# Spreading the bfloat16 weight stores over three visits, and four changes of order around a causal convolution

**Trace summary.** One profiled execution on the slowest core, in us unless ns is written; L12 is line 12 of the kernel. 1 busy time (PEld: TensorE's weight loads), 2 busy tenths in 40 slices (PEclk: granted clock), 3 DMA queues, 4 the chain that ended last, 5 costly groups with the idle time before them and its releaser, 6 DMA issues. The chain is left out here.

```text
span 6784.1 us, 95627 instructions; the slowest of 8 cores (6750.2 to 6784.1 us)
## 1 busy us (share of the span) xinstructions
PE 5967.9 (88%) x31961; PEld 3016.1 (44%) x31961; DVE 2226.1 (33%) x2804; ACT 1882.8 (28%) x2932; POOL 1056.1 (16%) x935
## 2 busy tenths in 40 slices
PE   5875988979879998997999899799998775999999
PEld 2342433354444444544444354544437553444444
DVE  2122121562231246323123632222265664222221
ACT  1112111631221245112123611221272664111211
POOL 4433232220221010113001011201100001000000
PEclk8987998999989999998999999899999998999999
DMA  7955766884453345445223432522236664655654
GB/s 179 241 156 151 218 175 177 211 240 121 149 149 118 120 148 163 140 130 156 77 73 109 128 117 80 158 85 69 88 122 187 190 186 137 200 178 177 209 163 136
DMA packets 847628, 1019.64 MB, mean 150 GB/s; under 512 B 206113, under 2 KB 694951, under 8 KB 836914
## 3 DMA queue, kind: packets, MB, share of 16 engines
q1 hardware_dynamic: 788594, 942.74, 47.2%
q10 hardware_dynamic: 58560, 70.79, 3.1%
HBM read 773.24 MB, written 240.12 MB: 149 GB/s over the span
## 5 line engine op out<-in xcount | busy, mean ns | idle before, releaser
L818 PE MATMUL bank<-p_h,p_slotA 128*128 128x512 bf16 x15360 | 3454.6, 383 | 136.6 <-DVE p_h L805 75.0
L818 PEld LDWEIGHTS bank<-p_h,p_slotA 128*128 128x128 bf16 x15360 | 1503.5, 98 | 2040.3 <-issue 313.6
L849 PE MATMUL bank<-p_G,p_slotB 128*128 128x512 bf16 x5632 | 1253.4, 385 | 96.4 <-POOL p_slotB L326 96.4
L840 DVE TENSOR_TENSOR p_G<-bank,p_sg 128x512 bf16<-128x512 f32 x704 | 484.5, 691 | 1887.5 <-PE bank L818 1772.4
L838 ACT ACTIVATE p_sg<-bank 128x512 f32<-128x512 f32 x704 | 419.0, 597 | 1951.7 <-PE bank L818 1837.1
L776 POOL TENSOR_TENSOR p_acc<-p_acc,p_sq 128x512 f32<-128x512 f32 x336 | 425.5, 1266 | 3123.8 <-ACT p_sq L774 3117.7
L849 PEld LDWEIGHTS bank<-p_G,p_slotB 128*128 128x128 bf16 x5632 | 557.3, 99 | 787.3 <-issue 143.7
L1095 DVE SCALAR_TENSOR_TENSOR p_cbuf<-bank,qkcol,p_cbuf 128x512 bf16<-128x512 f32 x384 | 579.3, 1559 | 323.2 <-ACT p_cbuf L1081 256.9
L774 ACT ACTIVATE p_sq<-p_xT 128x512 f32<-128x512 f32 x336 | 210.9, 629 | 1258.4 <-DVE p_xT L851 848.4
L851 DVE SCALAR_TENSOR_TENSOR p_xT<-bank,p_xT 128x512 f32<-128x512 f32 x256 | 176.9, 691 | 1117.5 <-PE bank L849 1117.5
L1130 PE MATMUL bank<-p_slotA,p_h 128*128 128x256 bf16 x3072 | 355.6, 278 | 1.8 <-POOL p_slotA L326 1.8
(11 more groups left out here) (88 smaller groups left out, 3150.2 us busy)
## 6 DMA issues: line engine op xcount, KB each, us to landing
p_slotA<-wA SPq DMA_DIRECT2D x530, 512.0 KB, 3.9
p_slotB<-wB SPq DMA_DIRECT2D x136, 704.0 KB, 4.4
p_stageF<-ffn_w_in SPq DMA_DIRECT2D x352, 256.0 KB, 6.1
wA<-p_slotA SPq DMA_DIRECT2D x110, 512.0 KB, 7.7
qk_s<-p_cbuf SPq DMA_DIRECT2D x192, 256.0 KB, 3.4
p_cbuf<-dg_s SPq DMA_DIRECT2D x64, 576.0 KB, 4.3
p_stageF<-ffn_w_out SPq DMA_DIRECT2D x64, 512.0 KB, 6.0
p_slotB<-wB SPq DMA_DIRECT2D x120, 256.0 KB, 3.3
```

The costliest lines, as they stand in the source:

```text
L818: op("pe", lambda e, dc=dc: e.matmul(b.t[:, :], sv[:, dc, half * 128:(half + 1) * 128], h[:, dc, :], start=(dc == 0), stop=(dc == DC - 1)) ...
L840: op("dve", lambda e: e.tensor_tensor(out=self.G[gs][:, j, :], in0=bu.t[:, :], in1=self.sg[k][:, :], op=ALU.mult), reads=[bu.res, self.sg_ ...
L849: op("pe", lambda e, j=j: e.matmul(b.t[:, :], sv[:, j, :], self.G[gs][:, j, :], start=(j == 0), stop=(j == FC - 1)), reads=[sres, self.G_r ...
```

**Timings so far.**

| what | before |
|---|---|
| median of 3 runs | 6790.47 us (6788.64 to 6900.03) |
| profiled execution, its time | 6785.92 us |
| its span on the slowest core | 6784.1 us |
| cores of that execution | 6750.2 to 6784.1 us, mean granted TensorE clock 0.945 to 0.948 |
| TensorE busy | 5967.9 us (88%) |
| VectorE, ScalarE, GpSimd busy | 33%, 28%, 16% |
| GpSimd cast of a 128x1024 weight part (L326) | 1054 ns |
| GpSimd add of the statistics (L776) | 1266 ns |
| eviction of an FFN-out bank (L851), square of it (L774) | 691 ns, 629 ns |

**Computes.**

```python
def swiglu_ffn(h, w_in, w_out):                      # w_in 1024 x 5632, w_out 2816 x 1024
    gate, up = jnp.split(h @ w_in, 2, axis=-1)
    return (jax.nn.silu(gate) * up) @ w_out

def conformer_conv_module(h, w_pw1, b_pw1, w_dw, b_dw, norm_g, w_pw2, b_pw2):
    a, gate = jnp.split(h @ w_pw1 + b_pw1, 2, axis=-1)
    u = a * jax.nn.sigmoid(gate)
    u = depthwise_causal_conv(u, w_dw) + b_dw        # width 31
    u = jax.nn.silu(rmsnorm(u, norm_g))
    return u @ w_pw2 + b_pw2

for layer in range(2):
    x = x + 0.5 * swiglu_ffn(rmsnorm(x, norm_g[layer, 0]), ffn_w_in[layer, 0], ffn_w_out[layer, 0])
    h = rmsnorm(x, norm_g[layer, 1])
    x = x + (conformer_conv_module(h, ...) if layer == 0 else dilated_attention_mixer(h, w_qkv, ..., w_o))
    x = x + 0.5 * swiglu_ffn(rmsnorm(x, norm_g[layer, 2]), ffn_w_in[layer, 1], ffn_w_out[layer, 1])
```

**Modification.**

1. A weight block is stored as bfloat16 on its first, second or third visit, by its index modulo 3 (in rings A and B alike); before that it is loaded as float32 and cast again. A staging buffer is marked busy from its load to its cast.
2. The second pointwise weights are four blocks of ring A (256 columns each), held for both tiles, in place of two times eight blocks of ring B.
3. The halo columns of the convolution input are tracked by resources of their own and copied right before the convolution of the chunk; a chunk is convolved two steps after its pointwise product, not one.
4. The two transfers behind the convolution's normalisation are issued from ScalarE's queue, the second two steps behind the first; before, the second came from SyncE's queue at once.
5. x of the next pair is fetched at the 13th Q/K unit, not at the first V unit; the first two tiles are fetched ahead of the weights. The last Q/K tail is put inside the first V unit.

```diff
-NA = 132
+NA = 136
@@ WStream.issue
+        visits = K.visits[self.kind]
+        store = visits[idx] == idx % 3
...
             if last:
                 self.done.add(k)
-                K.flush_stores(1)
+                K.flush_stores(0)
+            if last and store:
                 c = K.next_cst()
                 K.pending_stores.append(lambda: pg.op("sp", lambda e: e.dma_start(out=scr[idx][:, 0:nel], in_=slot[:, 0:nel]),
                                                       reads=[sres], writes=[scr_res[idx]], chan=c))
         K.loads.append([0, finish])
         if last:
-            conv.add(idx)
+            visits[idx] += 1
+            if store:
+                conv.add(idx)
@@ blocked
-        return ws.plan[ws.filled] not in conv and len(self.loads) >= NST
+        return ws.plan[ws.filled] not in conv and self.busy[self.stage_i % NST]
@@ preconv
-                while self.loads:
+                while self.loads or self.busy[self.stage_i % NST] or self.busy[(self.stage_i + 1) % NST]:
                     yield
@@ plans of the rings
-                    planB += list(range(0, 8)) + 2 * list(range(32, 40))
+                    planA += list(range(132, 136))
+                    planB += list(range(0, 8))
...
+                self.fetch_x(0, 0)
+                self.fetch_x(1, 1)
                 self.wpump()
@@ up_read, halo_in
+    def halo_in(self, s, c):
+        op = self.pg.op
+        up = self.up[s]
+        alias = [self.ctab_res] + self.qst_res + self.sqh_res
         if s == 0:
             op("pool", lambda e: e.tensor_copy(out=up[:, 4 * c:4 * c + 4, 0:8], in_=self.halo[:, 4 * c:4 * c + 4, :]),
-               reads=[self.halo_res], writes=w)
+               reads=[self.halo_res], writes=[self.uh_res[s][c]] + alias)
         else:
             op("pool", lambda e: e.tensor_copy(out=up[:, 4 * c:4 * c + 4, 0:8], in_=self.up[0][:, 4 * c:4 * c + 4, 128:136]),
-               reads=[self.up_res_sb[0][c]], writes=w)
+               reads=[self.up_res_sb[0][c]], writes=[self.uh_res[s][c]] + alias)
@@ conv_pair
             for s in range(2):
+                self.halo_in(s, c)
+            for s in range(2):
                 self.conv_chunk(s, c, st[s])
...
-            if s == 1 and c >= 1:
-                conv(c - 1)
+            if s == 1 and c >= 2:
+                conv(c - 2)
         while late:
             late.popleft()()
+        conv(DC - 2)
         conv(DC - 1)
...
-        self.active = "A" if self.defer else "B"
...
-        self.active = "B"
+        held = []
         for s in range(2):
-            self.conv_out(s)
+            self.conv_out(s, held)
@@ conv_norm
-                op("sp", lambda e: e.dma_start(out=h[:, c, :], in_=self.hs_d[s][c]),
-                   reads=[self.hs_res[s][c]], writes=[h_res[c]], chan=self.hr_ch[s][c % 2])
+    def h_read(self, s, c, h, h_res):
+        self.pg.op(STQ, lambda e: e.dma_start(out=h[:, c, :], in_=self.hs_d[s][c]),
+                   reads=[self.hs_res[s][c]], writes=[h_res[c]], chan=self.hr_ch[c % 4])
@@ conv_out
-            slot, sres = self.wsB.acquire()
-            sv = slot[:, 0:DC * 128].rearrange("p (a c) -> p a c", c=128)
+            if dc % 2 == 0 and s == 0:
+                held.append(self.wsA.acquire())
+            slot, sres = held[dc // 2]
+            sv = slot[:, :].rearrange("p (a c) -> p a c", c=256)
@@ qkv_pair
+            if k == 12 and nxt:
+                self.fetch_x(s, i + 2 + s)
```

More of the change, by code:

```diff
@@ L254, in __init__ @@
         self.convB = set()
+        self.visits = {"A": collections.Counter(), "B": collections.Counter()}
         self.stage_i = 0
+        self.busy = [False] * NST
         self.conv_i = 0
@@ L276, in srcA @@
             return self.d_pw1, c * 128, D + c * 128
+        if idx >= 132:
+            return self.d_pw2, (idx - 132) * 256, (idx - 132) * 256 + 128
         if idx < 120:
@@ L303, in load_part @@
         self.stage_i += 1
+        assert not self.busy[s]
+        self.busy[s] = True
         st, stres, ch = self.stageF[s], self.stage_res[s], self.stage_ch[s]
@@ L326, in cast_part @@
         pg.op("pool", lambda e: e.tensor_copy(out=out, in_=st[:, 0:n]), reads=[stres], writes=[sres])
+        self.busy[s] = False
     def pick(self):
@@ L355, in wforce @@
             elif self.blocked(ws):
-                self.loads.popleft()[1]()
+                if self.loads:
+                    self.loads.popleft()[1]()
+                else:
+                    self.pump2()
             else:
@@ L382, in preconv @@
                 self.stage_i += 1
+                self.busy[d] = True
                 yield
@@ L392, in preconv @@
                    reads=[ores], writes=[sres], chan=self.stage_ch[d])
+                self.busy[s] = False
+                self.busy[d] = False
                 yield
@@ L647, in alloc_phase1 @@
         self.up_res_sb = [mkres(DC) for _ in range(2)]
+        self.uh_res = [mkres(DC) for _ in range(2)]
         self.ctabw = flat[:, NU:NU + 2304].bitcast(F32)
@@ L673, in alloc_phase1 @@
         self.up_ch = [[pg.chan(f"up{s}_{i}") for i in range(2)] for s in range(2)]
-        self.hp_ch = [[pg.chan(f"hp{s}_{i}") for i in range(2)] for s in range(2)]
-        self.hr_ch = [[pg.chan(f"hr{s}_{i}") for i in range(2)] for s in range(2)]
+        self.hp_ch = [pg.chan(f"hp{i}") for i in range(4)]
+        self.hr_ch = [pg.chan(f"hr{i}") for i in range(4)]
         self.halo = sbp("halo", [P, 32, 8], BF16)
@@ L705, in load_dg, with fetch_x @@
                    reads=[self.dgs_res[c]], writes=[self.dg_res[k]] + self.r2_res + self.vst_res, chan=self.dg_ch[k])
+    def fetch_x(self, s, i):
+        xtm = self.x_tm[s]
+        self.pg.op("sp", lambda e: e.dma_start(out=xtm, in_=self.d_x[i * T:(i + 1) * T, :].rearrange("(p b) d -> p b d", b=4)),
+                   writes=self.G_res[s], chan=self.ch_xin[s])
     def load_x(self, s, i):
@@ L710, in load_x @@
         gres = self.G_res[s]
-        op("sp", lambda e: e.dma_start(out=xtm, in_=self.d_x[i * T:(i + 1) * T, :].rearrange("(p b) d -> p b d", b=4)),
-           writes=gres, chan=self.ch_xin[s])
-        yield
         a = self.new_stat()
@@ L725, in load_x @@
             yield
-        self.pre[s] = yield from self.stat_close(a)
+        self.pre[s] = yield from self.stat_close(a, 2 if i > 1 else 0)
     def norm_x(self, s, hb):
@@ L920, in up_read @@
         up = self.up[s]
-        w = [self.up_res_sb[s][c], self.ctab_res] + self.qst_res + self.sqh_res
+        alias = [self.ctab_res] + self.qst_res + self.sqh_res
+        src = self.up_d[s][c].rearrange("(q k) (p m) -> (k p) q m", q=4, p=4)
+        op("sp", lambda e: e.dma_start(out=up[:, 4 * c:4 * c + 4, 8:136], in_=src),
+           reads=[self.up_res[s][c]], writes=[self.up_res_sb[s][c]] + alias, chan=self.up_ch[s][c % 2])
+    def halo_in(self, s, c):
+        op = self.pg.op
+        up = self.up[s]
+        alias = [self.ctab_res] + self.qst_res + self.sqh_res
         if s == 0:
             op("pool", lambda e: e.tensor_copy(out=up[:, 4 * c:4 * c + 4, 0:8], in_=self.halo[:, 4 * c:4 * c + 4, :]),
-               reads=[self.halo_res], writes=w)
+               reads=[self.halo_res], writes=[self.uh_res[s][c]] + alias)
         else:
             op("pool", lambda e: e.tensor_copy(out=up[:, 4 * c:4 * c + 4, 0:8], in_=self.up[0][:, 4 * c:4 * c + 4, 128:136]),
-               reads=[self.up_res_sb[0][c]], writes=w)
-        src = self.up_d[s][c].rearrange("(q k) (p m) -> (k p) q m", q=4, p=4)
-        op("sp", lambda e: e.dma_start(out=up[:, 4 * c:4 * c + 4, 8:136], in_=src),
-           reads=[self.up_res[s][c]], writes=w, chan=self.up_ch[s][c % 2])
+               reads=[self.up_res_sb[0][c]], writes=[self.uh_res[s][c]] + alias)
     def conv_chunk(self, s, c, a):
         op = self.pg.op
-        up, ur = self.up[s], self.up_res_sb[s][c]
+        up, ur, uh = self.up[s], self.up_res_sb[s][c], self.uh_res[s][c]
         b = self.bank()
@@ L942, in conv_chunk @@
                                                              up[:, 4 * c + q, 8 - l:136 - l], start=(l == 0), stop=(l == LAG - 1)),
-                   reads=[dres, ur], writes=[b.res], inc=(q == 3 and l == LAG - 1))
+                   reads=[dres, ur, uh], writes=[b.res], inc=(q == 3 and l == LAG - 1))
         cres = [self.G_res[s][2 * c], self.G_res[s][2 * c + 1]]
@@ L1023, in conv_norm, with run_late, h_write, conv_out @@
                reads=cres, writes=[self.up_res_sb[s][c]])
[L1024 to L1030, removed]
-                op("sp", lambda e: e.dma_start(out=h[:, c, :], in_=self.hs_d[s][c]),
-                   reads=[self.hs_res[s][c]], writes=[h_res[c]], chan=self.hr_ch[s][c % 2])
-            late.append(move)
-        while late:
-            late.popleft()()
-    def conv_out(self, s):
+            late.append((1, lambda c=c: self.h_write(s, c, up)))
+            late.append((3, lambda c=c: self.h_read(s, c, h, h_res)))
+            late = self.run_late(late, False)
```

(31 more changed lines are left out.)

**Outcome.** The edit cost 3.1% of the run time.

The changed kernel takes 6999.55 us (median of 4 runs) beside 6789.56 us: 1.031 times the kernel before, 95% interval 1.0287 to 1.0333. The profiled execution took 6994.19 us, with spans of 6967.3 to 6992.6 us on the eight cores and a mean granted clock of 0.933 to 0.936. In some executions, of either kernel, one die of the chip runs at a lower granted clock than the other, so the ratio goes by executions without that, and the times of the experiments are die times, the median span of the four cores of a die that ran undisturbed.

The account below looks back on a forecast made before the run. TensorE works in order and nearly every idle stretch in the four passes adds to the end. 305 us removed and 146 added make 159 less; it took 6640 us, the gain being partly clock, range 6560 to 6730.

Parts of the forecast that it names:

- The step that failed first: Convolution's input waits, four passes: 65 of 113 us saved by consuming a chunk later; last two chunks wait about 5 us each.
- The second cost: FFN-out weights cast again: ten waits return in the second pass, five in the third; 96 us, plus about 40 of clock.
- the other ring: Weight blocks stored on later visits are cast again there too: 10 us added, beside the FFN-out waits.
- The clock term of the convolution: Convolution stretches run at a granted clock down to 0.80; with fewer gaps about 70 us come back.
- The second pointwise weights in the FFN-in ring: Second pointwise product: holding its weights in that ring ends nearly all of 32.4 + 69.4 us of waits; 100 us saved.
- The earlier fetch of x: Waits for x: most of 55.5 us after the first pass and some of the start are saved; 55 us.
- Fewer stores in the first pass: First pass: storing fewer weight blocks there saves 15 us.
- the 305 that the prediction had as removed: Sum of all savings over the passes: convolution waits, second pointwise weights, x, fewer stores and convolution clock; 305 us.
- The prediction's way to the other side: Last phase: a third of 76 background conversion parts could be left; 25 of some 8 us, TensorE idle, give 6840 us.

**Why the prediction was wrong.**

The prediction said 6640 us, faster by 150, in the range 6560 to 6730; measured were 6999.55 us, slower by 210 (1.031, interval 1.029 to 1.033). Two costs made the outcome: halo copies that wait for transfers whose data they do not use, some 176 us, which the prediction did not see, and repeated casts of weights, some 143 us, which it did. Either alone would have left the kernel slower than before (1.010 and 1.005); without both it is faster (0.9815). These shares and the times of single alterations below go by die times, the median span of a die's four cores, by which the kernel before takes 6746 us and the changed one would take about 6955 (worked out from 1.031).

**The step that failed first: the halo copies.** The convolution waited 113 us for its input in the kernel before. The prediction took 65 of them as saved, since a chunk is consumed one step later, and priced the moved copy at about 5 us for the last two chunks of each pass, for the work that stands ahead of it on GpSimd. Measured, the convolution waits 243 us, 228 of them in 30 waits for the first of the two copies of a chunk. GpSimd stands idle before the copies (204.9 us of its idle time there end with a transfer into the convolution input), because copies and reads mark the same shared resources as written: in the last pass the copy for chunk 1 waits for the read of chunk 5. The later step, meant to hide a transfer, is undone by waiting for a later transfer. The same marks were in the kernel before, and GpSimd waited there too (189.5 us); but there the copy stood in front of its own read, and TensorE lost 113 us by it and not 243.

With the reads and copies freed from each other, and all else as changed, the kernel took 6779 us. The halo part alone in the kernel before made it 1.019 times as long, and the change with this part alone undone took 6837 us, so the old order was the cheaper one. The shared marks stood in the diff; the prediction does not speak of them. Its price for its own mechanism was right where nothing is cast: with copies and reads freed, the last two chunks of the last pass waited 4.63 and 4.43 us. Over all passes the freed convolution still waits 90.3 us, so about 23 us were saved by consuming a chunk later (35 with all stores on visit one as well), and not 65.

**The second cost was foreseen and rightly sized.** A block stored on its second or third visit is loaded as float32 and cast again, and the cast stands on GpSimd behind the statistics of the output before. The prediction had ten FFN-out waits of 6.4 us return in the second pass and five in the third, 96 us, with 40 us of clock and 10 us on the other ring: 146 us. Measured: ten waits of 67.1 us together in the second pass and five of 33.1 us in the third, 36 us more busy time in the FFN-out matmuls, 14 us more on the other ring. With all stores on visit one and all else as changed the kernel took 6812 us, about 143 less, and the wait fell back to 96.4 us. The spread of stores alone in the kernel before makes it 1.031 times as long: there the second pointwise product also waits for casts, 87.5 us in place of 32.4.

**The clock term of the convolution had the wrong sign.** 70 us were to come back with fewer gaps in the convolution, 40 to go with the new FFN-out waits. TensorE's busy time for the same work rose by 67.5 us instead. These are the two groups in the kernel before:

```profile
L849 PE MATMUL bank<-p_G,p_slotB 128*128 128x512 bf16 x5632 | 1253.4, 385 | 96.4 <-POOL p_slotB L326 96.4
L941 PE MATMUL bank<-p_cbuf 128*128 128x128 bf16 x2304 | 172.2, 245 | 114.9 <-DMA p_cbuf<-up_d 113.0
```

After, the FFN-out matmuls take 1289.3 us, 36 more, near the 40 foreseen. The convolution's take 200.9 us, 29 more and not 70 less; with copies and reads freed they take 162.2. In the last pass of the changed kernel the 72 matmuls of a chunk take 5.5 to 7.0 us, each time after a wait of 3.4 to 8.6 us, and 4.21 us in the kernel with reads and copies freed where there is no wait. Each such wait costs another 1.3 to 2.8 us behind it. The 70 were also too many for the convolution's own matmuls: at 4.21 us for 72, all 2304 would take 135 us, 37 less than before (an estimate from these rows). The granted clock in the convolution of the last pass, in windows of the changed kernel and then of the one with reads and copies freed (length, TensorE busy, clock, DMA share, GB/s):

```profile
4437.00:4560.00 123.00, 78.28 (x708) 0.79 0.35 104
```

```profile
4290.00:4365.00 75.00, 62.60 (x648) 0.91 0.55 169
```

The Trainium skill (TensorE: Matmul & The Clock Gate, "Loop structure matters more than you think") says that a long wait between matmuls, in its example for a DMA, lets the array go cold, so that the matmul behind it runs cold. The trace agrees, for waits that end with GpSimd as well: 6.99 us for a chunk behind a wait of 4.63 us, 4.21 us behind waits of 1.2 and 1.3.

**What held.** The second pointwise weights in the FFN-in ring: 100 us expected, 102.5 measured (both waits gone). The earlier fetch of x: 55 expected, 68.6 measured (80.8 to 12.2). Fewer stores in the first pass: 15 expected; the waits for casts of the FFN-in ring fell there by 16 (30.8 to 14.9), but between the two kernels with freed copies that differ in the stores alone by 6 only (22.6 to 16.8), so most of the 16 is not shown to come from the stores. In later passes 14 came back (1.8 to 15.4), about the 10 foreseen.

**What was not counted.** In the changed kernel TensorE waits 35 us more for the input of the second pointwise product (15.1 to 50.0), 47 us more for the eviction of Q/K banks (27.6 to 74.7, all lines), and 26 us more for statistics (43.4 to 69.8), together 108 us. With both costs removed the three are 51.5, 99.6 and 72.3 us, 137 above the kernel before, so neither the casts nor the halo order makes them; the new place of the second transfer (ScalarE's queue), of the second pointwise weights, of the Q/K tail and of the fetch of x are open to it, and none was tried. That kernel also keeps 78 us of waits for halo copies, where 48 were to be left, and its TensorE is busy for 5963.7 us, 4 less than before in place of 70. This is, by the waits, why it gains 125 us and not 290 (the 305 that the prediction had as removed, less the 15 for spread stores).

So the distance of some 360 us between forecast and outcome is, by the traces, 195 us in the convolution's waits (130 more in place of 65 less), 99 us in the clock of its matmuls (29 more in place of 70 less) and the 108 us not counted, 402 in all, less some smaller terms that came out better. The prediction's way to the other side, a drain of the background conversion at the end of the first phase, did not happen: its last store of a converted block in the changed trace is at 4112 us, long before that phase ends.

**What to carry to other kernels.**

Follow each resource that a moved operation marks, not only the data that it reads: two streams that both mark a shared buffer as written wait for each other in program order, and moving one later ties it to the other's latest transfer. A wait that the profile shows today for a structural reason (a cast queued behind the statistics of the work before) comes back at about the same price, here 6.4 us each before and 6.7 us each where it returned, wherever the change brings its cause back; count the occurrences from the code. Beside each wait of several microseconds on TensorE, reckon with a second cost in clock, here 1.3 to 2.8 us behind each, and do not count on more clock back than the matmuls now take above their fastest pace.

**What the runs showed of the hardware.**

With the copies freed, waits of 1.2 to 1.3 us before a burst of 72 convolution matmuls cost nothing beyond themselves (4.21 us, as without a wait), while a wait of 4.63 us was followed by 6.99 us and one of 4.43 us by 6.43 us for the same burst. Length alone does not give the price: in the changed kernel two waits of 5.29 us were followed by 5.59 and 6.87 us. Here they are in its last pass:

```profile
4457.43 5.59 PE L970 MATMUL bank<-p_cbuf 128*128 128x128 bf16 x72 [5.29 <-POOL p_cbuf L955]
...
4475.23 6.87 PE L970 MATMUL bank<-p_cbuf 128*128 128x128 bf16 x72 [5.29 <-POOL p_cbuf L955]
```

The FFN-out wait in the first pass did not move with the number of stores: 15 waits and 96.4 us with all stores in that pass, 15 waits and 96.5 us with a third of them. That fits the prediction's account, an order on GpSimd and not a lack of transfer rate; another order of the casts was not tried.
